# Attention scores as two one-pass products of split queries and keys, and the gate's Silu taken apart into exponentials, in a hybrid decoder layer

## The chip, the cores and the metric

One core of a Trainium2 chip runs the whole layer. The metric is the device time of one execution in microseconds (us); lower is better. The core has a tensor engine (TensorE, PE in the profile), a vector engine (DVE), ScalarE (ACT), GpSimd (POOL) and SyncE (SP), which here only issues transfers. Each engine works through its own queue in order; semaphores tie the queues together.

## The reference, cut to what matters

A sequence of 1024 tokens of width 1024 passes through a token mixer with three groups of heads, and then through a mixture of experts. Everything is float32. The parts that this case touches:

```
fq, fk, fv, ff, hq, hf, hi, hg, pu = split(h @ w_in)
F = cumsum(log_sigmoid(ff + bias))                     # one curve per attention head
logits[t, s] = q_t.k_s / 8 + F[t] - F[s]               # 6 heads of 64, s <= t
o_fox  = rms_norm(softmax(logits) @ v)                 # softmax over s
o_hgrn = rms_norm(recurrence(hq, hf, hi)) * silu(hg)   # 6 heads, 3 pairs
out    = concat(o_fox, o_hgrn, o_pool) @ w_out
```

## The kernel before, in words

Everything is written out by hand, engine by engine, in program order. The stages that matter here follow one another on TensorE.

The recurrence stage (about 228 to 425 us) interleaves two kinds of work in 23 slots, `for n in range(SLOTS + 1)` on every engine. In slot n TensorE computes half a block of the remaining input projections (128 rows by 512 tokens): first three blocks of queries (`B_FQ`), three of keys (`B_FK`), two of the pooling input (`B_PU`), three of the gate (`B_HG`), in two PSUM banks that alternate. Between the pieces of a projection it does one step of the recurrence for pair i of heads, seven slots a pair (`PER_PAIR`). Weights and activations of the projections are split into a rounded part and its remainder (`_hi`, `_lo`), and each product is three one-pass products (`proj_piece`).

`stage_half` copies a finished half block from PSUM into `stage`: ScalarE the first half of a block, the vector engine the second. SP spills `stage` to DRAM, `qk_rows` for queries and keys, `late_rows` for the rest, since the layout is channels by tokens and a block holds two heads.

The attention stage (431 to 569) takes 48 units, six heads of eight query blocks each. Unit n is head n // 8, block q = n % 8, with (q + 1) * 128 keys. `load_pair` has SP load a head's queries (`QA`) and keys (`KA`) into one of two buffers, 64 channels, with the curve F and rows of ones below them, so that one float32 product of all 128 rows gives q.k + F[t] - F[s]. TensorE then does, per turn of its loop:

```
fox_scores(n)          # into PSUM banks 0/1 or 2/3
fox_transpose(n - 1)   # of the exponentials of unit n-1
fox_values(n - 2)
```

The vector engine adds the mask to the last 128 keys and takes the maximum (`fox_max`); ScalarE takes the exponentials (`fox_prob`), copies transposes out (`fox_probT`) and outputs (`fox_out`). Once per head the two engines also do the normalization of a finished pair (`norm_square`, `norm_sum`, `norm_root`, `norm_scale`) and the turned heads' copies; `gated_heads` multiplies the recurrence's heads by the gate.

At unit 6 ScalarE loads the table of Silu, does one pass over the gate's 3072 columns, and loads the table of exponential and logarithm again. POOL computes the pooling meanwhile. The output projection follows, which waits (`wo_in`) for its weights `wo_a`, `wo_b` and for the modulation rows `mod`, all loaded by SP during the attention. The router and the experts come last, from about 740 us on; nothing of them is touched.

Of the kernel before, what the change touches and what calls it, by code (L numbers as in the profile page):

```python
# [43 lines left out]
P = 128  # L44
# [43 lines left out]
LEVELS = 5  # L88
USES = 9
# [43 lines left out]
def build(nc, a, out):  # L133
# [18 lines left out]
    qk_rows = nc.dram_tensor("qk_rows", [2, NH * HD, S], F32, kind="Internal").ap()  # L152
# [4 lines left out]
    with ExitStack() as ctx:  # L157
# [94 lines left out]
        QA = [put(f"QA{e}", [P, S], offset=r_at + 8192 * e) for e in range(2)]  # L252
        KA = [put(f"KA{e}", [P, S], offset=r_at + 8192 * e + 4096) for e in range(2)]
# [5 lines left out]
        f_neg = put("f_neg", [NH, S], offset=pt_at + 6 * 4096)  # L259
        ones_row = put("ones_row", [NH, S], offset=pt_at + AT_STAGE * 4096)  # L260
        stage = put("stage", [P, 2, HALF], offset=pt_at + AT_STAGE * 4096)
# [7 lines left out]
        qe = [put(f"qe{n}", [P, S], offset=pt_at + 4096 * b) for n, b in enumerate((7, AT_GATE))]  # L269
# [196 lines left out]
        def spill(b):  # L466

            if b < B_PU:
                i = (b - B_FQ) % PAIRS
                return qk_rows[(b - B_FQ) // PAIRS, P * i:P * (i + 1), :], qk_out  # L470
            return late_rows[b - B_PU], late_out
# [6 lines left out]
        def use(i, name):  # L478

            if name == "qe":  # L480
                return qe[i % 2][:], USES * i + 6
# [11 lines left out]
        def _(sp):  # L493
# [38 lines left out]
            for b in range(3, B_FQ + 3):  # L532
                if b == 5:

                    sp.wait_ge(f_up, 2)
                    sp.dma_start(f_rows[0], f_sum[:]).then_inc(rows_out, 16)
                    sp.dma_start(f_rows[1], f_neg[:]).then_inc(rows_out, 16)
                load_weights(b)

            for b in range(B_FQ, NB):  # L540
                rows, done = spill(b)
                sp.wait_ge(stage_act, b - B_FQ + 1)
                sp.dma_start(rows[:, 0:HALF], stage[:, 0, :]).then_inc(done[0], 16)
                if b + 3 < NB:
                    load_weights(b + 3)
                sp.wait_ge(stage_dve, b - B_FQ + 1)
                sp.dma_start(rows[:, HALF:S], stage[:, 1, :]).then_inc(done[1], 16)

            def load_pair(i):
                for e in range(2):  # L550
                    if i == 0:
                        sp.wait_ge(qk_rows_up, 2)
                    else:
                        sp.wait_ge(s_done, 16 * i - 8 + 8 * e)
                    head = slice(HD * (2 * i + e), HD * (2 * i + e + 1))
                    sp.dma_start(QA[e][0:HD, :], qk_rows[0, head, :]).then_inc(qk_in[e], 16)
                    sp.dma_start(KA[e][0:HD, :], qk_rows[1, head, :]).then_inc(qk_in[e], 16)
                    sp.dma_start(QA[e][HD + 1:HD + 2, :], f_rows[0, 2 * i + e:2 * i + e + 1, :])\
                        .then_inc(qk_in[e], 16)
                    sp.dma_start(KA[e][HD:HD + 1, :], f_rows[1, 2 * i + e:2 * i + e + 1, :])\  # L560
                        .then_inc(qk_in[e], 16)

            sp.wait_ge(rows_out, 32)
            for h in range(2):
                sp.wait_ge(qk_out[h], 32 * PAIRS)
            load_pair(0)
            sp.wait_ge(ho_mm, PAIRS)
            for h in range(2):
# [4 lines left out]
                .then_inc(late_in, 16)  # L573
            sp.wait_ge(mod_out, 16)
# [3 lines left out]
            load_pair(1)  # L578
            sp.dma_start(wo_a[:], wout_v[:, 0:6, :]).then_inc(wo_in, 16)
            sp.dma_start(X[:], x_v).then_inc(x_again, 16)  # L580
            sp.wait_ge(pooled_up, 2)
            sp.dma_start(wo_b[:], wout_v[:, 6:8, :]).then_inc(wo_in, 16)
            load_pair(2)
# [58 lines left out]
        def _(pe):  # L642
# [108 lines left out]
            def proj_slot(n, k0, k1):  # L751
# [4 lines left out]
                if k0 == 0:  # L756
                    pe.wait_ge(wt_lo, b + 1)
                    if n < 2:
                        pe.wait_ge(f_up, 1)
                    else:  # L760
                        pe.wait_ge((stage_act, stage_dve)[h], n // 2)
# [52 lines left out]
            def outputs(i):  # L814
# [4 lines left out]
                for c in range(T):  # L819
                    o = PS[:, 4 + c // 4, c % 4 * P:(c % 4 + 1) * P]  # L820
                    if c > 0:
                        mm(o, qe[i % 2][:, tokens(c)], states[:, c, :], start=True, stop=False)
# [23 lines left out]
            def fox_scores(n):  # L846
# [5 lines left out]
                if q == 0:  # L852
                    pe.wait_ge(qk_in[e], 64 * i + 64)
# [49 lines left out]
            pe.wait_ge(stage_act, SLOTS // 2)  # L903
            pe.wait_ge(stage_dve, SLOTS // 2)
# [22 lines left out]
            pe.wait_ge(wo_in, 48)  # L927
# [150 lines left out]
        def _(act):  # L1078
# [110 lines left out]

            def stage_half(b):  # L1190
                k = b - B_FQ
                act.wait_ge(proj_mm, 2 * b + 1)
                if k == 0:
                    act.wait_ge(f_up, 1)
                elif k <= 2 * PAIRS:
                    act.wait_ge(qk_out[0], 16 * k)
                else:
                    act.wait_ge(late_out[0], 16 * (k - 2 * PAIRS))
                A(stage[:, 0, :], PS[:, 6, :], ACT.Copy,
                  scale=float(HD) ** -0.5 if b < B_FK else 1.0).then_inc(stage_act, 1)  # L1200
# [16 lines left out]
            def decay_ends(i):  # L1217
                ends = b_sum[:, i, :].rearrange("p (c t) -> p c t", t=P)[:, :, P - 1]
                A(el[:, i % 2, :], ends, ACT.Exp)
                if i >= 2:  # L1220
                    act.wait_ge(ho_mm, i - 1)
                A(qe[i % 2][:], b_sum[:, i, :], ACT.Exp).then_inc(exp_up, 1)
# [23 lines left out]
            for n in range(SLOTS + 1):  # L1246
                i, u = divmod(n - 1, PER_PAIR)
                if n % 2 == 1:
                    stage_half(B_FQ + n // 2)
                elif n >= 2 and B_FQ + n // 2 + 1 < NB:  # L1250
# [78 lines left out]

            for n in range(UNITS + 2):  # L1330
# [116 lines left out]
        def _(v):  # L1447
# [116 lines left out]
            for b, (kind, i) in enumerate(FIRST):  # L1564
                weights_lo(b + 2)
                if b == 2:
# [5 lines left out]
                    V.tensor_scalar(f_neg[:], f_sum[:], -1.0, None, ALU.mult).then_inc(f_up, 1)  # L1572
                if kind == "f":
# [10 lines left out]

            def stage_half(b):
                k = b - B_FQ
                v.wait_ge(proj_mm, 2 * b + 2)
                if 1 <= k <= 2 * PAIRS:
                    v.wait_ge(qk_out[1], 16 * k)
                elif k > 2 * PAIRS:  # L1590
                    v.wait_ge(late_out[1], 16 * (k - 2 * PAIRS))
                V.tensor_scalar(stage[:, 1, :], PS[:, 7, :], float(HD) ** -0.5 if b < B_FK else 1.0,
                                None, ALU.mult).then_inc(stage_dve, 1)
# [52 lines left out]
            for n in range(SLOTS + 1):  # L1646
                i, u = divmod(n - 1, PER_PAIR)
                if n % 2 == 0 and n >= 2:
                    stage_half(B_FQ + n // 2 - 1)
# [22 lines left out]
            for rows in (QA[0], KA[0]):  # L1672
# [593 lines left out]
```

## Time and profile before

| | us |
|---|---|
| Median of 3 runs | 1359.86 (1359.26 to 1362.03) |
| The profiled execution | 1358.16 |
| Its span, first to last instruction | 1356.3 |
| TensorE busy in the span | 1214.1 (90%) |
| Vector engine busy | 872.4 (64%) |
| ScalarE busy | 697.5 (51%) |
| POOL busy | 394.0 (29%) |
| Mean granted clock of TensorE | 0.958 of full speed |

The profile is one execution. Busy time is that of an engine's own instructions; a matmul's end is modelled, and consecutive matmuls overlap by some 0.2 us in the rows, so a product's cost is read from start to start. "L863" is line 863 of the kernel before.

### The profile page before, as it was taken

What the parts mean: (1) busy time and instruction counts of PE and PEld (TensorE: products, weight loads), DVE (VectorE), ACT (ScalarE), POOL (GpSimd) and SP (SyncE); (2) the same over time, 40 slices, a digit from 0 to 9 for tenths busy, and PEclk for the clock granted to TensorE, in tenths of its full rate; (3) what the DMA queues carried; (4) which work ended last, traced back from release to release, by engine and by line L of the source; (5) the groups of instructions that cost most, each with busy time, mean ns of one, the idle gap of its engine ahead of it and who ended that gap; (6) DMA issues with size and microseconds to landing.
All of it is one profiled execution on the core that took longest, in us unless ns stands there. A gap on an engine that the chain in (4) does not pass through costs nothing.

```text
span 1356.3 us, 17840 instructions
## 1 busy us (share of the span) xinstructions
PE 1214.1 (90%) x6132; PEld 958.7 (71%) x6132; DVE 872.4 (64%) x1199; ACT 697.5 (51%) x966; POOL 394.0 (29%) x361
## 2 busy tenths in 40 slices
PE   2789899999998899999982799999999999999980
PEld 2679887787776677745552577788888888888860
DVE  5498733554444666411116488899999999999973
ACT  5411244424332655511111476778777778777752
POOL 5400100212121920043332133233444444333323
PEclk9879999999998999999986899999999999999995
DMA  9836212221204170021112999899777272626327
GB/s 309 269 124 217 94 31 68 66 63 55 63 31 155 49 280 17 0 96 78 62 63 76 364 368 382 312 344 335 247 247 247 62 241 51 235 61 210 99 47 263
DMA packets 110261, 216.50 MB, mean 160 GB/s; under 512 B 5114, under 2 KB 49242, under 8 KB 110082
## 3 DMA queue, kind: packets, MB, share of 16 engines
q1 hardware_dynamic: 100052, 180.01, 37.5%
q0 software_dynamic: 9488, 33.20, 10.1%
q10 hardware_dynamic: 672, 2.62, 0.5%
q8 instruction: 32, 0.52, 0.2%
q14 instruction: 17, 0.14, 0.0%
HBM read 180.10 MB, written 35.72 MB: 159 GB/s over the span
## 4 chain that ended last, share of the span: by engine, by line
PE 75%; DMA 11%; DVE 9%; ACT 2%; issue 2%; POOL 1%; SPq 1%; DVEq 0%; ACTq 0%; POOLq 0%
PE PS L968 8%; PE PS L1011 7%; PE PS L1010 7%; PE PS L1009 7%; PE PS L726 5%; DMA wg<-in_expert_w_gate 4%; PE PS L727 4%; PE PS L728 4%; PE PS L1025 4%; PE PS L1030 4%; PE PS L1026 4%; PE PS L888 3%; PE PS L863 3%; PE PS L778 3%; DVE ada_sum L1469 3%; DMA ada<-in_w_ada 2%
## 5 line engine op out<-in xcount | busy, mean ns | idle before, releaser
L1009 PE MATMUL PS<-w_hi,XT_hi 128*128 128x512 f32 x496 | 200.1, 403 | 7.9 <-DVE w_lo L1894 6.3
L1011 PE MATMUL PS<-w_hi,XT_lo 128*128 128x512 f32 x496 | 195.3, 394 | 0.0
L1010 PE MATMUL PS<-w_lo,XT_hi 128*128 128x512 f32 x496 | 194.9, 393 | 0.0
L2201 POOL TENSOR_TENSOR w_lo<-wu,w_hi 128x1024 fp32r<-128x1024 f32 x31 | 88.3, 2847 | 347.6 <-ACT w_hi L1392 347.6
L1894 DVE TENSOR_TENSOR w_lo<-wg,w_hi 128x1024 fp32r<-128x1024 f32 x124 | 146.1, 1221 | 17.2 <-ACT w_hi L1392 15.2
L1392 ACT ACTIVATE w_hi<-wu 128x1024 fp32r<-128x1024 f32 x124 | 131.3, 1062 | 44.3 <-PE PS L1030 32.8
L1894 DVE TENSOR_TENSOR w_lo<-wd,w_hi 128x1024 fp32r<-128x1024 f32 x124 | 148.4, 1219 | 1.3 <-ACT w_hi L1392 1.3
L1392 ACT ACTIVATE w_hi<-wg 128x1024 fp32r<-128x1024 f32 x124 | 124.5, 1060 | 30.8 <-DMA wg<-in_expert_w_gate 30.8
L1392 ACT ACTIVATE w_hi<-wd 128x1024 fp32r<-128x1024 f32 x124 | 124.0, 1064 | 1.2
L726 PE MATMUL PS<-hT_hi,w_t_hi 128*128 128x512 f32 x272 | 113.2, 416 | 2.9 <-DVE w_t_lo L1513 2.9
L1009 PEld LDWEIGHTS PS<-w_hi,XT_hi 128*128 128x128 f32 x496 | 94.1, 190 | 28.2 <-issue 4.8
L1894 DVE TENSOR_TENSOR w_lo<-wu,w_hi 128x1024 fp32r<-128x1024 f32 x93 | 108.3, 1221 | 8.8 <-ACT w_hi L1392 8.8
L1011 PEld LDWEIGHTS PS<-w_hi,XT_lo 128*128 128x128 f32 x496 | 93.7, 189 | 20.0
L727 PE MATMUL PS<-hT_lo,w_t_hi 128*128 128x512 f32 x272 | 107.6, 396 | 0.0
L728 PE MATMUL PS<-hT_hi,w_t_lo 128*128 128x512 f32 x272 | 107.6, 396 | 0.0
L1010 PEld LDWEIGHTS PS<-w_lo,XT_hi 128*128 128x128 f32 x496 | 94.0, 189 | 17.8
L1025 PE MATMUL PS<-w_hi,hidT_hi 128*128 128x512 f32 x248 | 96.8, 390 | 0.7 <-ACT hidT_hi L1421 0.7
L1026 PE MATMUL PS<-w_lo,hidT_hi 128*128 128x512 f32 x248 | 96.7, 390 | 0.0
L968 PE MATMUL PS<-wo_a,PT 128*128 128x512 f32 x192 | 85.0, 592 | 0.0
L1030 PE MATMUL PS<-w_hi,hidT_lo 128*128 128x512 f32 x248 | 76.9, 391 | 0.0
L2072 POOL TENSOR_TENSOR dk<-dk,PT 128x512 f32<-128x512 f32 x15 | 20.5, 1365 | 165.4 <-ACT dk L1205 97.9
L968 PEld LDWEIGHTS PS<-wo_a,PT 128*128 128x128 f32 x192 | 35.9, 190 | 42.6 <-issue 42.6
(318 smaller groups left out, 2358.7 us busy)
## 6 DMA issues: line engine op xcount, KB each, us to landing
wg<-in_expert_w_gate SPq DMA_DIRECT2D x16, 2048.0 KB, 14.8
wu<-in_expert_w_up SPq DMA_DIRECT2D x16, 2048.0 KB, 14.0
wd<-in_expert_w_down SPq DMA_DIRECT2D x16, 2048.0 KB, 15.1
ada<-in_w_ada SPq DMA_DIRECT2D x16, 1024.0 KB, 5.4
w_t<-in_w_in SPq DMA_DIRECT2D x17, 512.0 KB, 4.2
ada_first<-in_w_ada SPq DMA_DIRECT2D x8, 1024.0 KB, 10.6
X<-in_x SPq DMA_DIRECT2D x1, 4096.0 KB, 22.3
acc_rows<-X SPq DMA_DIRECT2D x8, 512.0 KB, 2.6
```

Source lines behind the costliest of these rows:

```text
L726: mm(o, hi[:, k, :], hT_hi[:, k, half], start=(k == 0), stop=False)
L727: mm(o, hi[:, k, :], hT_lo[:, k, half], start=False, stop=False)
L728: return mm(o, lo[:, k, :], hT_hi[:, k, half], start=False, stop=(k == K - 1))
L968: m = mm(PS[:, t % 2 * 2 + h, :], PT[:, k, tokens(t)], w[:, h * CH:(h + 1) * CH], start=(k == 3), stop=(k == 2))
L1009: mm(o, XT_hi[s][:, k, :], hi, start=(k == 0), stop=False)
L1010: mm(o, XT_hi[s][:, k, :], lo, start=False, stop=False)
L1011: m = mm(o, XT_lo[s][:, k, :], hi, start=False, stop=(k == K - 1))
L1025: mm(o, hidT_hi[:, k, :], w_hi[:, place(p), h, :], start=(k == 0), stop=False)
L1026: mm(o, hidT_hi[:, k, :], w_lo[:, place(p), h, :], start=False, stop=False)
L1030: m = mm(PS[:, 5 + h, :], hidT_lo[:, k, :], w_hi[:, place(p), h, :], start=False, stop=(k == FC - 1))
L1392: A(w_hi[:, place(p)], weights(c, s), ACT.Copy).then_inc(hi_up, 1)
L1894: return V.tensor_tensor(dst, src, hi.bitcast(F32), ALU.subtract)
```

## The change

Queries and keys are now kept split: ScalarE rounds a half block of the projection to `stage_hi`, the vector engine takes the remainder to `stage_lo` from the same PSUM bank, for both halves of each of the six blocks, and both are spilled (`hi_rows`, `lo_rows`). The curve F is split in the same way (`f_neg`, `f_low`); F[t], the same for all keys of a query, is left out of the logits, which the softmax does not notice. A unit's scores are two one-pass products into the same bank: `qa`, `ka` hold the rounded parts (64 rows) and two rows each for the curve and the ones; `qb`, `kb` hold remainder over rounded, and rounded over remainder, 128 rows.

Head 0 has its buffers where the recurrence's second score buffer and the log keys of two pairs were, and is loaded within the recurrence stage, ahead of the last three blocks' spills. Each head is loaded by itself (`load_head`, eight transfers). What overlaps those buffers, two sixths of `wo_a` and the modulation rows, is loaded at the end of head 4. One buffer (`qe`) of the recurrence is no longer doubled. The Silu becomes x times exp(-ln(1 + exp(-x))): nine passes of ScalarE over 1024 columns, one after each of nine units (`GATE_STEPS`), with no table load, and one product per pair on the vector engine.

```diff
+GATE_STEPS = (4, 5, 6, 10, 11, 12, 18, 19, 20)
...
-        QA = [put(f"QA{e}", [P, S], offset=r_at + 8192 * e) for e in range(2)]
-        KA = [put(f"KA{e}", [P, S], offset=r_at + 8192 * e + 4096) for e in range(2)]
+        q_at = [(mod_at + 16384, mod_at + 20480, pt_at + AT_LNK * 4096, pt_at + (AT_LNK + 1) * 4096),
+                (r_at, r_at + 4096, r_at + 8192, r_at + 12288)]
+        qa, ka, qb, kb = ([put(f"{name}{e}", [P, S], F32R, offset=q_at[e][n]) for e in range(2)]
+                          for n, name in enumerate(("qa", "ka", "qb", "kb")))
...
+            def load_head(h):
+                e, rows = h % 2, slice(HD * h, HD * (h + 1))
+                if h >= 2:
+                    sp.wait_ge(s_done, 8 * h - 8)
+                else:
+                    sp.wait_ge(qk_rows_up, h + 1)
+                for dst, src in ((qa[e][0:HD, :], hi_rows[0, rows, :]),
+                                 (ka[e][0:HD, :], hi_rows[1, rows, :]),
+                                 (ka[e][HD:HD + 1, :], f_rows[0, h:h + 1, :]),
+                                 (ka[e][HD + 1:HD + 2, :], f_rows[1, h:h + 1, :]),
+                                 (qb[e][0:HD, :], lo_rows[0, rows, :]),
+                                 (qb[e][HD:P, :], hi_rows[0, rows, :]),
+                                 (kb[e][0:HD, :], hi_rows[1, rows, :]),
+                                 (kb[e][HD:P, :], lo_rows[1, rows, :])):
+                    sp.dma_start(dst.bitcast(F32), src).then_inc(qk_in[e], 16)
...
+                if b == B_HG - 1:
+                    for h in range(2):
+                        sp.wait_ge(qk_out[h], 64 * PAIRS)
+                    load_head(0)
+
+            load_head(1)
             sp.wait_ge(ho_mm, PAIRS)
...
+            load_head(2)
+            sp.dma_start(wo_a[:, 2:6, :], wout_v[:, 2:6, :]).then_inc(wo_in, 16)
+            sp.dma_start(X[:], x_v).then_inc(x_again, 16)
+            load_head(3)
+            load_head(4)
+            sp.wait_ge(pooled_up, 2)
+            sp.dma_start(wo_b[:], wout_v[:, 6:8, :]).then_inc(wo_in, 16)
+            load_head(5)
+            sp.wait_ge(s_done, UNITS - 8)
+            sp.dma_start(wo_a[:, 0:2, :], wout_v[:, 0:2, :]).then_inc(wo_in, 16)
...
-                    m = mm(PS[:, n % 2 * 2 + c, 0:u], QA[e][:, tokens(q)],
-                           KA[e][:, 512 * c:512 * c + u], start=True, stop=True)
+                    keys = slice(512 * c, 512 * c + u)
+                    mm(PS[:, n % 2 * 2 + c, 0:u], qa[e][0:HD + 2, tokens(q)], ka[e][0:HD + 2, keys],
+                       start=True, stop=False)
+                    m = mm(PS[:, n % 2 * 2 + c, 0:u], qb[e][:, tokens(q)], kb[e][:, keys],
+                           start=False, stop=True)
...
+            def stage_split(b, h):
+                k = b - B_FQ
+                act.wait_ge(proj_mm, 2 * b + h + 1)
+                if k == 0:
+                    act.wait_ge(f_up, 1)
+                else:
+                    act.wait_ge(qk_out[h], 32 * k)
+                A(stage_hi[:, h, :], PS[:, 6 + h, :], ACT.Copy,
+                  scale=float(HD) ** -0.5 if b < B_FK else 1.0).then_inc(stage_act, 1)
...
+            def gate_step(m):
+                g, kind = m // 3, m % 3
+                x, s = PT[:, AT_GATE + g, :], PT[:, AT_ON + g, :]
+                act.wait_ge(late_in, 32)
+                if kind == 0:
+                    A(s, x, ACT.Exp, scale=-1.0).then_inc(silu_up, 1)
+                    return
+                act.wait_ge(silu_up, m)
+                if kind == 1:
+                    A(s, s, ACT.Ln, bias=1.0).then_inc(silu_up, 1)
+                else:
+                    A(s, s, ACT.Exp, scale=-1.0).then_inc(silu_up, 1)
...
-                if n == 6:
-                    table(SILU_SET)
-                    act.wait_ge(late_in, 32)
-                    gates = PT[:, AT_GATE:AT_GATE + PAIRS, :].rearrange("p b e -> p (b e)")
-                    A(gates, gates, ACT.Silu).then_inc(silu_up, 1)
-                    table(LN_EXP_SET)
+                if n in GATE_STEPS:
+                    gate_step(GATE_STEPS.index(n))
...
+            def stage_split(b, h):
+                k = b - B_FQ
+                v.wait_ge(stage_act, 2 * k + h + 1)
+                if k > 0:
+                    v.wait_ge(qk_out[h], 32 * k)
+                V.scalar_tensor_tensor(stage_lo[:, h, :], PS[:, 6 + h, :],
+                                       float(HD) ** -0.5 if b < B_FK else 1.0,
+                                       stage_hi[:, h, :].bitcast(F32), ALU.mult,
+                                       ALU.subtract).then_inc(stage_dve, 1)
...
+            def ones_rows(e):
+                m = V.memset(qa[e][HD:HD + 2, :].bitcast(F32), 1.0)
+                m.then_inc(qk_rows_up, 1)
...
+                if n >= 1 and split_slots(n - 1):
+                    stage_split(B_FQ + (n - 1) // 2, (n - 1) % 2)
+                elif n % 2 == 0 and n >= 2:
+                    stage_half(B_FQ + n // 2 - 1)
+                if n == 2 * PER_PAIR + 2:
+                    v.wait_ge(ho_mm, PAIRS - 1)
+                    ones_rows(0)
...
-                v.wait_ge(silu_up, 1)
+                if half == 0:
+                    v.wait_ge(silu_up, 3 * x + 3)
+                    step(V.tensor_tensor(PT[:, AT_GATE + x, :], PT[:, AT_GATE + x, :],
+                                         PT[:, AT_ON + x, :], ALU.mult))
```

The first place is the vector engine at the end of the recurrence's pair 0, slot 7. `scores` is the buffer of the recurrence's masked copies, `states` its running states, `dk` the decays of the next pair. Before:

```order
L1637 SCALAR_TENSOR_TENSOR states<-states,el,PS 64x64 x12
L1615 MEMSET waited 128x1
L1616 COPY_PREDICATED scores_130<-pair_mask,PS 128x2x512
L1615 MEMSET waited 128x1
L1616 COPY_PREDICATED scores_130<-pair_mask,PS 128x2x512
L1551 TENSOR_SCALAR minus_mid<-PT 128x8
```

And now:

```order
L1704 SCALAR_TENSOR_TENSOR states<-states,el,PS 64x64 x12
L1644 SCALAR_TENSOR_TENSOR stage_lo<-PS,stage_hi 128x512
L1682 MEMSET waited 128x1
L1683 COPY_PREDICATED scores_137<-pair_mask,PS 128x2x512
L1682 MEMSET waited 128x1
L1683 COPY_PREDICATED scores_137<-pair_mask,PS 128x2x512
L1602 TENSOR_SCALAR minus_mid<-PT 128x8
```

The remainder's pass, which waits for ScalarE's `stage_hi`, stands ahead of the masked copies and of `minus_mid`, for which ScalarE's exponentials of pair 1 wait.

The second place is SP's queue around the loads of the attention's first heads. Before, behind the last spill of the recurrence stage:

```order
L547 DMA late_rows<-stage 128x512 [waits stage_dve]
L556 DMA QA_116<-qk_rows 64x1024 [waits qk_out1,qk_rows_up,qk_out0,rows_out]
L557 DMA KA_118<-qk_rows 64x1024
L558 DMA QA_116<-f_rows 1x1024
L560 DMA KA_118<-f_rows 1x1024
L556 DMA QA_117<-qk_rows 64x1024 [waits qk_rows_up]
```

And now, some slots earlier:

```order
L562 DMA late_rows<-stage 128x512 [waits stage_dve]
L579 DMA qa_116<-hi_rows 64x1024 [waits qk_rows_up,qk_out1,qk_out0]
L579 DMA ka_118<-hi_rows 64x1024
L579 DMA ka_118<-f_rows 1x1024 x2
L579 DMA qb_120<-lo_rows 64x1024
L579 DMA qb_120<-hi_rows 64x1024
L579 DMA kb_122<-hi_rows 64x1024
L579 DMA kb_122<-lo_rows 64x1024
L562 DMA late_rows<-stage 128x512 [waits stage_act]
```

Head 0's loads moved ahead of the spills of the last three blocks (the last row is the first of these); head 1's stand where head 0's stood.

The third place is ScalarE's queue in the attention's head 0, from the output copy (`OF`) of one unit on. Before, at unit 6:

```order
L1301 ACTIVATE OF<-PS 128x65 [waits pv_done]
L1085 ACT_TABLE_LOAD
L1348 ACTIVATE PT<-PT 128x3072 [waits late_in]
L1085 ACT_TABLE_LOAD
L1287 ACTIVATE probT<-PS 128x512 [waits pv_done,t_done]
L1296 ACTIVATE prob<-PS,nmax 128x1024 [waits t_done,max_up]
```

And now, at units 4 and 5:

```order
L1343 ACTIVATE OF<-PS 128x65 [waits pv_done]
L1377 ACTIVATE PT<-PT 128x1024 [waits late_in]
L1329 ACTIVATE probT<-PS 128x512 [waits pv_done,t_done]
L1338 ACTIVATE prob<-PS,nmax 128x768 [waits t_done,max_up]
L1343 ACTIVATE OF<-PS 128x65 [waits pv_done]
L1356 ACTIVATE norm_r<-norm_ms 128x16 [waits ms_up]
L1358 ACTIVATE norm_r<-norm_r 128x16 [waits act_step]
L1381 ACTIVATE PT<-PT 128x1024 [waits silu_up,late_in]
```

The block of three became single passes, and the wait for the gate's load (`late_in`) moved two units forward.

## Rows read from the trace of the kernel before

**Rows 1.** Stage window of the attention: busy time by engine, granted clock, DMA share, GB/s.

```profile
431.00:569.00 138.00, 130.62 (x833) 102.26 (x834) 79.08 (x143) 78.81 (x165) 41.35 (x28) 0.97 0.32 112
```

**Rows 2.** Groups in 228 to 425: busy, mean ns, idle before and releasers.

```profile
L778 PE MATMUL PS<-dk 64*128 64x128 f32 x480 | 34.9, 284 | 4.1 <-DVE scores L1616 2.0 <-POOL dk L2072 2.0
...
L1592 DVE TENSOR_SCALAR stage<-PS 128x512 f32<-128x512 f32 x11 | 7.6, 692 | 73.4 <-PE PS L728 73.4
...
L1199 ACT ACTIVATE stage<-PS 128x512 f32<-128x512 f32 x11 | 6.5, 594 | 57.5 <-PE PS L728 57.5
```

**Rows 3.** Timeline at the seam: start, length, engine, instruction, idle before and releaser.

```profile
424.85 1.02 ACT L1241 ACTIVATE HO<-PS 128x1024 f32<-128x1024 f32 x1 [10.08 <-PE PS L824]
...
430.80 1.62 PE L863 MATMUL PS<-KA,QA 128*128 128x128 f32 x4 [5.98 <-DMA KA<-f_rows]
```

**Rows 4.** The chain at the seam, in order of time: start, length, what.

```profile
425.18 0.51 SPq L556
...
427.27 3.40 DMA KA<-f_rows
```

**Rows 5.** Window behind the first score, columns as in rows 1.

```profile
431.00:437.00 6.00, 5.67 (x15) 3.05 (x16) 2.17 (x6) 2.92 (x7) 0.00 (x0) 0.52 1.02 350
```

**Rows 6.** Timeline, TensorE: the scores of unit 0 of heads 1 to 3.

```profile
449.78 0.41 PE L863 MATMUL PS<-KA,QA 128*128 128x128 f32 x2
...
477.20 0.41 PE L863 MATMUL PS<-KA,QA 128*128 128x128 f32 x2
...
498.75 0.41 PE L863 MATMUL PS<-KA,QA 128*128 128x128 f32 x2
```

**Rows 7.** Timeline, TensorE, head 3: scores (L863) and transposes (L875).

```profile
504.86 0.84 PE L863 MATMUL PS<-KA,QA 128*128 128x384 f32 x2
...
507.30 0.55 PE L875 MATMUL PS<-ident,prob 128*128 128x128 f32 x3 [0.29 <-ACT prob L1296]
...
511.78 0.71 PE L875 MATMUL PS<-ident,prob 128*128 128x128 f32 x5
...
516.47 1.91 PE L863 MATMUL PS<-KA,QA 128*128 128x512 f32 x4
...
518.22 0.93 PE L875 MATMUL PS<-ident,prob 128*128 128x128 f32 x7
...
526.41 0.84 PE L863 MATMUL PS<-KA,QA 128*128 128x384 f32 x2
```

**Rows 8.** Timeline, TensorE: one-pass products of a projection.

```profile
204.76 0.40 PE L726 MATMUL PS<-hT_hi,w_t_hi 128*128 128x512 f32 x1
205.00 0.40 PE L727 MATMUL PS<-hT_lo,w_t_hi 128*128 128x512 f32 x1
```

**Rows 9.** Timeline, ScalarE, head 3: exponentials of units 2 and 3.

```profile
506.66 0.58 ACT L1296 ACTIVATE prob<-PS,nmax 128x384 f32<-128x384 f32 x1 [0.33 <-DVE nmax L1684]
...
508.57 0.70 ACT L1296 ACTIVATE prob<-PS,nmax 128x512 f32<-128x512 f32 x1
```

**Rows 10.** Groups in 425 to 572, columns as in rows 2.

```profile
L1684 DVE TENSOR_REDUCE nmax<-PS 128x1 f32<-128x1024 f32 x6 | 7.3, 1224 | 0.2
...
L1348 ACT ACTIVATE PT<-PT 128x3072 f32<-128x3072 f32 x1 | 2.8, 2768 | 0.0
...
L1085 ACT ACT_TABLE_LOAD x2 | 2.6, 1283 | 0.0
```

**Rows 11.** Transfers issued in 420 to 600: KB, median us from issue to landing.

```profile
PT<-late_rows SPq DMA_DIRECT2D x1, 1536.0 KB, 7.8
```

**Rows 12.** Timeline at the end of the recurrence's pair 0, three engines.

```profile
286.00 2.53 DVE L1616 COPY_PREDICATED scores<-pair_mask,PS 128x1024 f32<-128x1024 uint32 x2
...
286.76 0.60 ACT L1199 ACTIVATE stage<-PS 128x512 f32<-128x512 f32 x1 [8.58 <-PE PS L728]
...
288.66 0.35 ACT L1162 ACTIVATE dk<-ln_k,PT 128x64 f32<-128x64 f32 x1 [1.30 <-DVE minus_mid L1551]
...
295.05 1.16 PE L778 MATMUL PS<-dk 64*128 64x128 f32 x16
```

More of the change, by code:

```diff
@@ L533, in _ @@
                 if b == 5:
-                    sp.wait_ge(f_up, 2)
-                    sp.dma_start(f_rows[0], f_sum[:]).then_inc(rows_out, 16)
-                    sp.dma_start(f_rows[1], f_neg[:]).then_inc(rows_out, 16)
+                    sp.wait_ge(f_up, 3)
+                    sp.dma_start(f_rows[0], f_neg[:].bitcast(F32)).then_inc(rows_out, 16)
+                    sp.dma_start(f_rows[1], f_low[:].bitcast(F32)).then_inc(rows_out, 16)
                 load_weights(b)
-            for b in range(B_FQ, NB):
[L541 to L566, printed above, removed]
+            def spill_split(b, h):
+                rows, k = slice(P * ((b - B_FQ) % PAIRS), P * ((b - B_FQ) % PAIRS + 1)), (b - B_FQ) // PAIRS
+                cols = slice(HALF * h, HALF * (h + 1))
+                sp.wait_ge(stage_act, 2 * (b - B_FQ) + h + 1)
+                sp.dma_start(hi_rows[k, rows, cols], stage_hi[:, h, :].bitcast(F32))\
+                    .then_inc(qk_out[h], 16)
+                sp.wait_ge(stage_dve, 2 * (b - B_FQ) + h + 1)
+                sp.dma_start(lo_rows[k, rows, cols], stage_lo[:, h, :].bitcast(F32))\
+                    .then_inc(qk_out[h], 16)
@@ new lines, in spill_late @@
+            def spill_late(b, h):
+                sp.wait_ge(*staged(2 * (b - B_FQ) + h))
+                sp.dma_start(late_rows[b - B_PU, :, HALF * h:HALF * (h + 1)], stage[:, h, :])\
+                    .then_inc(late_out[h], 16)
+            def load_head(h):
[13 more added lines that the diff above has]
+                    sp.dma_start(dst.bitcast(F32), src).then_inc(qk_in[e], 16)
@@ L567, in _ @@
+            sp.wait_ge(rows_out, 32)
+            for b in range(B_FQ, NB):
+                for h in range(2):
+                    (spill_split if b < B_PU else spill_late)(b, h)
+                    if h == 0 and b + 3 < NB:
+                        load_weights(b + 3)
+                if b == B_HG - 1:
+                    for h in range(2):
+                        sp.wait_ge(qk_out[h], 64 * PAIRS)
+                    load_head(0)
+            load_head(1)
             sp.wait_ge(ho_mm, PAIRS)
@@ L821, in outputs @@
                     if c > 0:
[L822 removed]
+                        mm(o, qe[:, tokens(c)], states[:, c, :], start=True, stop=False)
                     for e in range(2):
@@ L902, in _ @@
             pe.wait_ge(consts, 1)
-            pe.wait_ge(stage_act, SLOTS // 2)
-            pe.wait_ge(stage_dve, SLOTS // 2)
+            for n in range(SLOTS - 2, SLOTS):
+                pe.wait_ge(*staged(n))
             pe.wait_ge(ho_out, PAIRS)
@@ L1671, in _ @@
             v.wait_ge(proj_mm, 2 * NB)
-            for rows in (QA[0], KA[0]):
-                step(V.memset(rows[HD:P, :], 0.0))
-                m = V.memset(rows[HD:HD + 2, :], 1.0)
-            m.then_inc(qk_rows_up, 1)
+            ones_rows(1)
             def fox_max(n):
@@ L2085, in _ @@
                 G_.tensor_tensor(d, d, PT[:, AT_HO + i, :], ALU.mult).then_inc(rq_up, 1)
-            pool.wait_ge(proj_mm, 2 * NB)
-            for rows in (QA[1], KA[1]):
-                step(G_.memset(rows[HD:P, :], 0.0))
-                m = G_.memset(rows[HD:HD + 2, :], 1.0)
-            m.then_inc(qk_rows_up, 1)
             pool.wait_ge(late_in, 32)
```

79 lines of the change are left out of this document (39 added, 40 removed).

## The prediction, made before the changed kernel had run

> **What bounds the kernel now.** The stage windows come first [rows 1]: in the attention (431 to 569) TensorE is busy for 130.62 of 138 us, and in the recurrence ahead of it it waited only 4.1 us for its products [rows 2]. So in both an edit counts by what it does to TensorE's own queue. Between them lies a gap: the first score starts at 430.80 after 5.98 us of idling, while ScalarE's copy of the recurrence's last product, the other thing that it needs, began at 424.85 and took 1.02 [rows 3]. The chain names what fills the gap [rows 4]: head 0's four loads, issued from 425.18 on, the last of them 3.40 us in landing. Then the clock [rows 5]: 0.52 granted from 431 to 437, in the main the lower of its two levels, 1.2 GHz, after that idling.
>
> Inside the attention I read the start of unit 0 of each head [rows 6]: 449.78, 477.20, 498.75. An ordinary head takes 21.55 us; head 1, in which ScalarE does the whole gate step, 27.42.
>
> One ordinary head is followed unit by unit [rows 7]. TensorE's order is: scores of unit n, transposes of n-1, values of n-2. The scores of unit 7 take from 516.47 to the transposes at 518.22: 1.75 us for 1024 keys. The transposes of unit 2 start 2.44 us after its scores and wait for the exponentials. So TensorE is nearly full, but around it runs a loop (scores, mask and maximum, exponentials, transposes) that is nearly as long.
>
> **The change, part by part.**
>
> *Scores.* 1024 keys cost 1.75 us. In the projections a one-pass product of 512 columns starts 0.24 us after the one before [rows 8]. Two of these per 512 keys make 0.95 of the 1.75. A head has 4608 keys in its eight units, so by width its scores fall from 7.9 to 4.3 us, and I take 4.4, since the narrowest will not scale all the way: 3.5 less, 21 over six heads. No one-pass product under 384 columns runs in the trace of before. Bounds: full scaling by columns, or no gain at 128 and 256 columns, which gives back 0.6 us a head; I stay by the first, the nearer to [rows 8].
>
> What of the 3.5 survives I worked out by writing the head down again from S(2), unit 2's scores, with each engine in its order and the durations of [rows 7, 9, 10] (maximum 1.22 at 1024 keys and less in proportion; exponentials 0.58 at 384 keys, 0.70 at 512). Starts of the transposes of units 2, 4 and 6 and of the next S(2), from S(2): before 2.4, 6.9, 13.4, 21.55; after 2.15, 6.2, 11.5, 19.6. Up to unit 5 the transposes now wait for exponentials. For unit 3 ScalarE's own row sets the start (exponentials of 2, output copy, square, probT copy: 506.66 to 508.57 [rows 9], then 0.70), which begins only 0.3 us sooner; for unit 5 the vector engine's norm sum does. TensorE idles some 2 us a head. So 1.95 us a head remain, 1.6 in the last, which has no successor: 11.4 together. Bounds: 6 (1 a head, if the two other engines' rows are tighter than I wrote them) and 21.
>
> *Entry.* Head 0's load now goes out in the last third of the recurrence (order rows below the diff), with two rows of ones to set. So ScalarE's copy, done at 425.87, releases the first score: 426.0 for 430.80, 4.8 us less (4 to 5). TensorE then idles about 1 us instead of 6, so I expect the full clock: the first 6 us of head 0 ran at about half. Part of that was waiting for other engines anyway; I take 2.5 (1 to 3).
>
> *Gates.* Gone are two table loads of 1.28 and a pass of 2.77 [rows 10] in one block of ScalarE, and with them head 1's excess over an ordinary head, 27.42 - 21.55 = 5.9 us. In their place stand nine passes over 1024 elements, about 1.05 each (a third of 2.77 plus the fixed part), and three products on the vector engine. Where ScalarE's row sets the start (units 2 to 4 of heads 1 and 2) the passes cost 1.1 a head in the same tally; in head 0 (units 4 to 6) 0.4. Together 2.6 (1 to 5). The products hide beside TensorE's values of the unit with most keys; uncovered they would be 1.2 each, 3.6.
>
> The Trainium skill's "ScalarE: Activation LUTs", section "What ACT_TABLE_LOAD costs", has about 2.7 us for a load; the row has 1.28. By the page's figure the two loads would be 5.4, some 2.8 more would go, and the sum would be 1338. The row decides.
>
> *The gates' load.* ScalarE meets it at unit 4 now, not 6, and behind the 1.5 MB of head 1. Before, its first part landed 7.8 us after issue [rows 11]. I reckon with issue at about 425.6, eight issues of 0.5 behind the last projection, and 9 us: 435, where the pass is ready for it at 434. With the second part 1.5 us (0 to 4).
>
> *Staging in the recurrence.* For the q and k blocks ScalarE now writes both halves and the vector engine the remainders of both: twelve slots of 0.59 + 0.69 [rows 2], where each engine had six. The bank is needed again only after the next slot's work, some 8 us. What is not covered is the vector engine's order: at odd slots it now first waits for the projection, then does its masked copies. At the end of pair 0 [rows 12] these began at 286.00; ScalarE's staging starts at 286.76, so with 0.6 and 0.7 they would follow at about 288.1. The next pair's exponentials, released at 288.66, move by 2.2, POOL's product with them, and TensorE's at 295.05, which now starts just behind that, waits about 1.2. Where the split of the weights stands ahead of masked copies that TensorE waits for, 0.6 comes on top, twice. Sum 2.3 (1 to 6, the upper end if five more slots wait the 0.69 of the added remainder).
>
> The rows of ones for head 0 make the vector engine wait about 5 us for pair 1's outputs; behind it stand one weight split and one level's subtractions, both needed more than a slot later, so nothing; 5 us if that cover is gone. The twelve more spills and the head loads on SP stand behind waits that were there before: nothing, or at most the 0.5 of an issue each.
>
> *Sum.* 11.4 + 4.8 + 2.5 + 5.9 - 2.6 - 1.5 - 2.3 = 18.2 us off. The profiled execution of before took 1358.16 us (its span 1356.3), the median is 1359.86. The sum gives 1340.0 from the one and 1341.7 from the other; I say 1341.
>
> **The rivals.**
>
> 1. *The loop, not TensorE, sets the head.* Waiting for exponentials eats the scores' gain: 1 us a head survives, and the gates cost 5. Then 6 + 4.8 + 2.5 + 5.9 - 5 - 1.5 - 2.3 = 10.4 off: 1349. For it: such a wait at unit 2 is there already [rows 7]. Against: from unit 6 on nothing lets TensorE go. Chance 0.16.
>
> 2. *The scores' gain survives almost whole*, the other engines moving forward with it: 21 instead of 11.4: 1331. Against it speaks ScalarE's row at units 2 and 3 [rows 9], which shorter scores do not shorten. 0.09.
>
> 3. *Staging lands on the path*: twelve slots of 1.28 us, 15 instead of 2.3: 1354. Against: the 4.1 us of waiting [rows 2]. 0.04.
>
> 4. *Slower: the head loads.* Each head now needs eight loads, six of them of half the partitions. If they land one after another at the 3.40 us that the chain shows for a small one [rows 4], a set takes 27 us where a head takes 19.6, and each of heads 1 to 5 comes 7.6 late: 38 in all, 1379. It decides from 23.3 us a set (19.6 + 18.2 / 5). Against: four loads issued from 425.18 on were there at 430.67, and 1.5 MB landed in 7.8 [rows 4, 11]. 0.04. The Trainium skill's "DMA: Bandwidth & Descriptors", section "Rules for kernel authors", says that two transfers to disjoint halves of the partitions serialize, which is how these are cut; by that rule the set is the sum of its parts, and the rows make that sum some 8 us.
>
> 5. *The scores gain nothing*: the one-pass form is no cheaper with these operands. 11.4 is gone, 1352. Against: [rows 8]. 0.03.
>
> **How the numbers follow.** The forecast has 0.64, from 1336 to 1347. The range takes in rival 1 and the near half of 2: 1333 to 1351, which leaves about 2 in 10. 0.2% is 2.7 us, about what a measurement of this kernel can tell from no change. Slower is rival 4 and a little for two costs at their upper ends together: 0.05; within 0.2%, such a pair without rival 4: 0.02; faster 0.93.
>
> **What would show it.** The first score about 1 us behind ScalarE's last copy of the recurrence, and no stretch at 1.2 GHz after it; scores of 1024 keys in 0.95 us; heads without gates 19.5 to 20 us apart, with gates about 20.7; TensorE's waits for exponentials grown to some 12 us in total; the recurrence 2 to 3 us longer, with a wait ahead of pair 1's first products. It would be wrong if a head stays above 21 us (rival 1), if TensorE waits for a load at a head's first score (rival 4), or if ScalarE stands still at the first gate pass for more than 4 us.

## The result, and the profile after

The changed kernel took 1352.76 us (median of 4 runs, 1350.14 to 1354.89) where the kernel before took 1359.92: a ratio of 0.9944, 95% interval 0.9923 to 0.9964. Measured once more, 11 runs gave 1355.96 (1349.53 to 1358.74) against 1359.65: 0.9966 (0.9953 to 0.9979). So it is faster, by 4 to 7 us and not by 18, outside the range given (1333 to 1351). Those 11 runs lie 9.2 us apart, the 16 of the kernel before in the same session 4.1; in two later sessions the kernel before had 7.0 (11 runs) and 5.2 (9 runs).

Stage windows of the changed kernel: the attention (busy us of PE, of its weight loads (PEld), of DVE, ACT and POOL, granted clock, DMA share, GB/s), and five stretches of 2 us inside it:

```profile
430.00:569.00 139.00, 123.35 (x843) 109.68 (x844) 86.41 (x150) 84.24 (x176) 42.21 (x28) 0.90 0.49 147
...
432.00:434.00 2.00, 1.91 (x8) 1.41 (x8) 1.02 (x3) 0.76 (x3) 0.00 (x0) 0.50 1.02 229
446.00:448.00 2.00, 2.00 (x12) 2.00 (x11) 1.08 (x2) 1.78 (x3) 1.98 (x1) 0.50 0.00 0
466.00:468.00 2.00, 2.00 (x11) 1.90 (x10) 1.91 (x2) 1.85 (x5) 1.92 (x2) 0.50 1.02 406
490.00:492.00 2.00, 2.00 (x10) 1.90 (x10) 0.47 (x2) 1.85 (x5) 0.00 (x0) 0.50 0.00 0
510.00:512.00 2.00, 1.62 (x13) 1.39 (x13) 1.21 (x4) 1.37 (x5) 0.00 (x0) 1.00 0.44 174
```

The granted clock over the stage fell from 0.97 [rows 1] to 0.90. Four times it is at 0.50, the lower level of 1.2 GHz, while TensorE is busy for 1.91 to 2.00 of the 2 us. From 501 on it is at 1.00.

The first score of each head, to be set against [rows 6]:

```profile
430.30 0.30 PE L894 MATMUL PS<-ka,qa 66*128 66x128 f32 x1 [1.42 <-ACT HO L1281]
...
452.77 0.31 PE L894 MATMUL PS<-ka,qa 66*128 66x128 f32 x1
...
477.15 0.31 PE L894 MATMUL PS<-ka,qa 66*128 66x128 f32 x1
...
501.07 0.31 PE L894 MATMUL PS<-ka,qa 66*128 66x128 f32 x1
...
520.59 0.31 PE L894 MATMUL PS<-ka,qa 66*128 66x128 f32 x1
...
540.49 0.31 PE L894 MATMUL PS<-ka,qa 66*128 66x128 f32 x1
```

The length of a head, from its first score to that of the next:

| | head 0 | 1 | 2 | 3 | 4 |
|---|---|---|---|---|---|
| before, us | 18.98 | 27.42 | 21.55 | 21.54 | 22.13 |
| after | 22.47 | 24.38 | 23.92 | 19.52 | 19.90 |
| forecast | 16.4 | 20.7 | 20.7 | 19.6 | 19.6 |

(Head 0's forecast follows from the terms: 18.98 - 1.95 - 2.5 + 0.4 + 1.5.) Heads 3 and 4, without gate passes, came as forecast. Heads 0 to 2 take 70.8 us together, 2.8 more than before (67.95). All of the miss in the attention is there. The waits of TensorE in them (start, length, group, and in brackets the idle time before it and what ended it):

```profile
445.34 1.54 PE L908 MATMUL PS<-ident,prob 128*128 128x128 f32 x6 [3.15 <-ACT prob L1338]
...
462.36 0.55 PE L908 MATMUL PS<-ident,prob 128*128 128x128 f32 x3 [2.34 <-ACT prob L1338]
...
465.32 1.12 PE L908 MATMUL PS<-ident,prob 128*128 128x128 f32 x4 [1.33 <-ACT prob L1338]
...
486.34 0.55 PE L908 MATMUL PS<-ident,prob 128*128 128x128 f32 x3 [1.06 <-ACT prob L1338]
...
489.30 1.11 PE L908 MATMUL PS<-ident,prob 128*128 128x128 f32 x4 [1.32 <-ACT prob L1338]
```

Each of the low stretches begins at such a wait or just behind it, and during it the same transposes of unit 3 take 1.12 us instead of 0.66. Behind the first wait stands ScalarE's first gate pass, which waits for a load; behind the second the vector engine's gate product. ScalarE's timeline:

```profile
442.96 1.06 ACT L1377 ACTIVATE PT<-PT 128x1024 f32<-128x1024 f32 x1 [3.18 <-DMA PT<-late_rows]
```

The pass waits for `late_in` to reach 32, a count that two loads raise by 16 each: the gate's, 1536 KB, and behind it the pooling input's, 1024 KB. Their transfers (KB, us from issue to landing):

```profile
PT<-late_rows SPq DMA_DIRECT2D x1, 1536.0 KB, 10.3
PT<-late_rows SPq DMA_DIRECT2D x1, 1024.0 KB, 12.2
```

Issued at 430.12 and 430.69, the gate was there at 440.4 and the pooling input at 442.9. ScalarE was ready at 439.78. So about 0.6 of its 3.18 us were for the gate, and the other 2.5 for rows that the pass does not read. No run gave the gate a count of its own.

The gate product, in the vector engine's timeline:

```profile
457.14 2.96 DVE L1791 TENSOR_TENSOR PT<-PT 128x1024 f32<-128x1024 f32 x1
```

The product took 2.96 us where I had 1.2, while POOL was multiplying two tensors of its own (456.67 to 459.02); the two later ones took 1.70 and 1.21. The Trainium skill's "SBUF — State Buffer", section "SBUF: two separate sides", says that a vector instruction with two inputs in SBUF and a POOL instruction that reads SBUF need the same pair of ports, held for a whole instruction by whichever came first. Behind POOL's products of two tensors these lengths agree with it: here and in six other profiles the vector engine's product ended 1.07 to 1.09 us after POOL's instruction. Started while POOL scaled one tensor (TENSOR_SCALAR), which reads SBUF too, it took 1.21 to 1.27 us in ten of eleven cases, as if alone; there the rows differ from the page, and they decide.

In the recurrence the waits grew from 4.1 [rows 2] to 6.0 us, 1.9 more for the 2.3 forecast. But behind one of them that was there before (2.00 us, for POOL) the clock fell:

```profile
L808 PE MATMUL PS<-dk 64*128 64x128 f32 x480 | 35.5, 288 | 6.0 <-DVE scores L1683 3.0 <-POOL dk L2145 3.0
```

```profile
361.86 1.78 PE L808 MATMUL PS<-dk 64*128 64x128 f32 x16 [2.00 <-POOL dk L2145]
```

The same 16 products take 1.16 at full clock. The recurrence's last products began at 428.32 instead of 424.26, 4.06 us later. Of this, 0.58 stood already at the recurrence's first products (237.64 for 237.06), 1.9 are the waits, and 1.6 the fall: with the gate's load first (below), where the clock did not fall there, the recurrence is 1.60 us shorter.

### The profile page after: what moved, and what is told of

The parts are those of the page before. It is cut to its first block, busy times and chain, and to the rows that moved or that the text cites. A ratio compares the mean times of both kernels' runs of the same rounds, so it can differ in the third digit from the quotient of the medians.

```text
span 1353.1 us, 17907 instructions
## 1 busy us (share of the span) xinstructions
PE 1207.0 (89%) x6132; PEld 967.7 (72%) x6132; DVE 880.5 (65%) x1207; ACT 702.9 (52%) x978; POOL 391.8 (29%) x357
## 4 chain that ended last, share of the span: by engine, by line
PE 70%; DMA 12%; DVE 10%; ACT 3%; issue 3%; POOL 1%; SPq 1%; DVEq 0%; ACTq 0%; POOLq 0%
PE PS L1001 8%; PE PS L1044 7%; PE PS L1043 7%; PE PS L1042 7%; PE PS L756 5%; DMA wg<-in_expert_w_gate 5%; PE PS L757 4%; PE PS L758 4%; PE PS L1058 4%; PE PS L1063 4%; PE PS L1059 4%; DVE ada_sum L1520 3%; PE PS L808 3%; DMA ada<-in_w_ada 3%; PE PS L921 2%
```

## The experiments

My theory after this, C: each wait of TensorE of a microsecond or more can be followed by a stretch at 1.2 GHz, and the gate passes, the product and the late loads opened such waits. The rivals: the waits alone, at full clock (L), falls by chance (R), other work of those heads (O). Theories that belong to one experiment alone are named there. Times are medians, ratios are to the kernel before in the same session; "heads" are the lengths of heads 0, 1, 2.

**The same kernel again** (no edit).

> The changed kernel once more, nothing edited. Theory C (each wait of TensorE of a microsecond or more in heads 0 to 2 is followed by a stretch at the lower clock, and that is where the expected gain went): the median again near 1352.8, and the low stretches at the same places, behind the waits at the first score, at unit 5 of head 0 and at units 2 and 3 of heads 1 and 2. Rival R (the clock falls by chance, not behind the waits): about the same median, but low stretches at other places or other in number.

1355.96 us. The low stretches came at the seam, behind the gate's load and in heads 1 and 2 again, but not at just the same waits: one behind a wait of 1.87 for unit 7 of head 1, none behind 0.69 and 1.34 at units 2 and 3 of head 2, and one in head 4 behind a wait of 0.98, where the first profile had none behind 0.97. Heads 22.00, 22.93, 23.91, and head 4 21.43. So a wait makes the fall possible, not certain: C, with a part of R. The 2.00 us wait of the recurrence, which all 14 profiles of this study have, was followed by the lower clock in 5 of them.

**No gates.**

```
-                if n in GATE_STEPS:
-                    gate_step(GATE_STEPS.index(n))
...
-                    v.wait_ge(silu_up, 3 * x + 3)
-                    step(V.tensor_tensor(PT[:, AT_GATE + x, :], ...
+                    v.wait_ge(late_in, 32)
```

> Leaves out the nine exponential and logarithm passes and the three products, so that the recurrence's heads are multiplied by the raw gate. Theory C: heads 0 to 2 take about 18, 20 and 20 us instead of 22.5, 24.4 and 23.9, no low stretch in heads 1 and 2: some 13 us less than the changed kernel, near 1340. Rival L (the passes cost only their own share of ScalarE's row, my 2.6 plus 1.5 for the load): near 1349. Rival O (the pooling on POOL and the head loads slow heads 0 to 2): near 1352, the heads as slow as before.

The kernel leaves out the passes and the products. 1343.40 us, 0.9876 (0.9859 to 0.9893). Heads 16.84, 19.65, 19.99, and no low stretch in heads 1 and 2: C, and O is out. From the first score to the last transposes 117.31 us, against 129.74 in the profile of the repeat: the gates cost 12.4 us there, where my terms had 2.6 + 1.5.

**Filler on TensorE.**

```
+FILL = {5: 8, 10: 8, 11: 4, 18: 3, 19: 4}
...
+                if n - 1 in FILL:
+                    pe.wait_ge(ptb, copied_b(n - 2))
+                    for _ in range(FILL[n - 1]):
+                        mm(PS[:, 5, :], qb[n // 8 % 2][:, 0:P], kb[n // 8 % 2][:, 0:512], ...
```

> The changed kernel with 27 more one-pass products of 512 columns, some 6.3 us of extra work on TensorE, put ahead of the transposes that wait (unit 5 of head 0: 8, units 2 and 3 of heads 1 and 2: 8, 4, 3, 4); they write a free PSUM bank and nothing reads them. Theory C (the lower clock follows TensorE's waiting): fewer or shorter low stretches in heads 0 to 2, and the kernel 3 to 8 us faster than the changed kernel although it does more. Rival R (the clock falls by chance or by something else): no faster, and up to 3 slower, since the filler can outlast a wait.

1345.83 us, 0.9897 (0.9877 to 0.9918). Here are the windows of the three stretches that were low in the changed kernel, and one filled wait of TensorE (unit 2 of head 1, eight filler products and the transposes behind them):

```profile
444.00:452.00 8.00, 8.00 (x68) 7.41 (x67) 5.06 (x10) 5.67 (x11) 7.52 (x7) 1.00 0.61 136
460.00:470.00 10.00, 9.12 (x71) 8.20 (x69) 9.53 (x13) 6.72 (x14) 9.51 (x8) 1.00 1.02 408
470.00:492.00 22.00, 20.21 (x151) 17.65 (x148) 17.38 (x28) 15.23 (x32) 13.46 (x10) 1.00 0.40 94
```

```profile
455.01 1.99 PE L948 MATMUL PS<-kb,qb 128*128 128x512 f32 x8
456.85 0.49 PE L909 MATMUL PS<-ident,prob 128*128 128x128 f32 x3
```

In these windows the clock is at 1.00 throughout, and heads are 18.96, 21.51, 21.67. Where no filler stands in the attention it still fell: at the seam, and behind a wait of 0.95 us in head 4, which took 22.82. A kernel with 6.3 us more work for TensorE is 6 to 9 us faster by the ratios, and its interval lies below that of both measurements of the changed kernel. That speaks for C against L and R: in heads 0 to 2 the lower clock cost, by one profile of each, 6.7 us (68.84 - 62.14, against the repeat) to 8.6 (70.77 - 62.14). What the passes, the product and the load cost at full clock is 62.14 - 56.48 (no gates) = 5.7, near my 4.1.

**The gate's load first.**

```
-            load_head(1)
             sp.wait_ge(ho_mm, PAIRS)
...
+            load_head(1)
             load_head(2)
```

> The loads of gate and pooling input go out ahead of head 1's eight loads. Theory C: ScalarE's 3.2 us at unit 4 and TensorE's wait behind it go, and with them the stretch at the lower clock in units 5 and 6, another 3: near 1347. Rival L: only the 3.2, near 1349.6. Rival Q (head 1's loads, now later, hold up unit 8): 1352 or more, with TensorE waiting for a load at head 1's first score.

1347.09 us, 0.9920 (0.9906 to 0.9935). Heads 18.29, 20.35, 22.77; TensorE's wait at unit 5 shrank from 3.15 and 2.35 to 1.41, no load is waited for at head 1's first score, and in the attention the seam's low stretch alone is left. The time is C's, but more than the one stretch went: in this profile the waits of 1.33 and 1.32 us in heads 1 and 2 were not followed by a fall, which the theory does not say. Head 2 is long at full clock: a wait of 1.59 us for unit 7 of head 1 stands in it, behind a product of the normalization that took 2.74 us beside POOL.

**Early scores.**

```
-            pe.wait_ge(ho_out, PAIRS)
             for n in range(UNITS + 2):
...
+                if n == 1:
+                    pe.wait_ge(ho_out, PAIRS)
                 if 1 <= n <= UNITS:
                     fox_transpose(n - 1)
```

> TensorE's wait for ScalarE's last copy of the recurrence (1.42 us of idling) stands ahead of the first transposes instead of the first scores, which don't touch those banks. Theory C: no idling of more than a microsecond at the seam, full clock in head 0's first units: 1.4 plus 2 to 2.5, near 1349. Rival L: the first transposes are paced by mask, maximum and exponentials anyway, so at most 1.4 less: 1351.5 to 1352.8, and the low stretch stays.

1351.48 us, 0.9940 (0.9927 to 0.9953): not to be told from the changed kernel's first measurement, and just touching the repeat's interval. The window where that had 0.50, and what became of the gain, in TensorE's timeline:

```profile
432.00:434.00 2.00, 1.61 (x13) 1.39 (x13) 1.14 (x3) 1.62 (x4) 0.00 (x0) 1.00 1.00 227
```

```profile
429.12 0.30 PE L908 MATMUL PS<-ident,prob 128*128 128x128 f32 x1 [1.00 <-ACT prob L1339]
...
443.43 1.54 PE L908 MATMUL PS<-ident,prob 128*128 128x128 f32 x6 [5.35 <-ACT prob L1339]
```

The seam's low stretch is gone, as C had it, and ScalarE comes to its first gate pass sooner and stands there 3 us longer (5.39 for 2.39 in the repeat). TensorE's wait grew with it from 2.35 to 5.35, and the clock fell behind that wait as it had before. So the time is L's, though not for L's reason. In the eight profiles with the 1.42 us wait at the seam the clock fell in all eight.

**Both together.** (The last two edits.)

> Both edits together: gate and pooling loads ahead of head 1's, and the first scores not behind ScalarE's last copy. Theory C: the entry's gain was eaten by the wait for the gate's load when made alone (its wait grew from 2.35 to 5.35 us), and is kept now: no low stretch from 427 to 447, first score near 426 and head 1's at 443 to 444, 3 to 5 us less than with the load's edit alone (1347.1): 1343. Rival L: the loads still bound head 0 and only 1 us is left: 1346.

1347.48 us, 0.9923 (0.9898 to 0.9948): L's number, nothing gained on the load's edit alone. The reason is in ScalarE's timeline:

```profile
439.10 1.06 ACT L1378 ACTIVATE PT<-PT 128x1024 f32<-128x1024 f32 x1 [3.69 <-DMA PT<-late_rows]
```

The gate was issued at 427.41, ahead of head 1's loads, and took 7.2 us to land: it was there at 434.6, before ScalarE was ready at 435.41. The pooling input, issued at 427.83, took 11.2 and came at 439.0, and the pass waits for both. By these rows it would not have waited at all for the gate alone, an estimate that no run tests.

**The Silu in one block again.**

```
-                if n in GATE_STEPS:
-                    gate_step(GATE_STEPS.index(n))
+                if n == 6:
+                    table(SILU_SET)
+                    ...
+                    A(gates, gates, ACT.Silu).then_inc(silu_up, 1)
+                    table(LN_EXP_SET)
```

> The gate's Silu as before the change, one block at unit 6 with two table loads, no products; the split scores and everything else stay. By the prediction's terms (5.9 for the block, 2.6 and 1.5 for pieces and load) it should be 1.8 us slower than the changed kernel. Theory C (pieces cost 13 us with the clock): the block costs one wait of 3 to 4 us and one low stretch, 7 to 8, so it is about 5 us faster than the changed kernel: near 1350.

1345.43 us, 0.9906 (0.9884 to 0.9928). Heads 16.93, 26.06, 19.43: 62.4 instead of 68.8 to 70.8. The block's excess is 26.06 - 19.43 = 6.6, as the prediction had it (5.9); it is one wait, 3.90 us, and one low stretch. (At the seam and in head 4 the clock fell as well.) The interval lies below the repeat's and just touches the first measurement's. So the pieces, where this change put them and with what they wait for, cost more than the block that they replace; the rest of the change carries the gain.

**The remainder pass behind the masked copies.**

```
+                late = n >= 1 and split_slots(n - 1) and n % 2 == 1
...
                     if u == 5:
                         carry_states(i)
+                if late:
+                    stage_split(B_FQ + (n - 1) // 2, (n - 1) % 2)
```

> At the odd slots the vector engine's remainder pass stands behind its masked copies, middle and carries instead of ahead of them. Theory S (my staging term is the order of this pass): the waits that grew or are new in the recurrence (1.43 for 1.01, 0.96 and 0.57) go back, TensorE's stage 2 us shorter, the total 2 us less. Rival B (the passes cost the same wherever they stand, since projections wait for the bank): no gain, a wait for the staged block instead.

1351.26 us, 0.9948 (0.9930 to 0.9966): not to be told from the changed kernel. The group of the recurrence's products:

```profile
L808 PE MATMUL PS<-dk 64*128 64x128 f32 x480 | 34.9, 284 | 5.0 <-DVE scores L1683 3.0 <-POOL dk L2148 2.0
```

5.0 us of waits for 6.0: the one ahead of pair 1's first products (0.96) went, the growth at two others stayed. S holds for that one wait.

**The gate passes at units 5 to 7**, with both edits from above, and the product at unit 0 of the next head.

```
-GATE_STEPS = (4, 5, 6, 10, 11, 12, 18, 19, 20)
+GATE_STEPS = (5, 6, 7, 13, 14, 15, 21, 22, 23)
...
+                if 1 <= h <= PAIRS and q == 0:
+                    v.wait_ge(silu_up, 3 * h)
+                    step(V.tensor_tensor(PT[:, AT_GATE + h - 1, :], ...
```

> Loads of the gate first, early scores, and the nine passes after units 5, 6 and 7 of heads 0 to 2 (at the units with most keys, where TensorE has the longest work) instead of 4 to 6 and 2 to 4; the vector engine's product stands at unit 0 of the next head. Theory C (the passes cost through the waits that they open at narrow units): heads 0 to 2 near 17, 19.7 and 20, as without gates, 10 to 12 us less than the changed kernel: 1342 to 1344. Rival P (the passes cost wherever they stand, since ScalarE's row is full): no better than with the two first edits alone, 1347.

1342.90 us, 0.9883 (0.9865 to 0.9901): C's number, 4.6 below the same without the move (1347.48; the two intervals overlap slightly), and faster than both kernels. Heads 19.14, 19.86, 20.95, and no low stretch in the attention, although four waits of 1.45 to 1.92 us are left there: once more a wait alone does not decide. One of them, new, 1.92 us, stands at head 1's first score, for the last of its eight loads, which now go out later:

```profile
446.39 0.30 PE L894 MATMUL PS<-ka,qa 66*128 66x128 f32 x1 [1.92 <-DMA kb<-lo_rows]
```

**The same, with the remainder pass behind.**

> The same, and the remainder pass behind the masked copies at odd slots of the recurrence. 1 us less than without it, as that edit alone took the 0.96 us wait ahead of pair 1's first products: 1341 to 1343. Rival: its gain alone (some 3 us in the median) was the scatter of the clock; no difference.

1342.56 us, 0.9873 (0.9854 to 0.9892): no difference that can be told, though the 0.96 us wait is gone.

**The same, with filler.** (`FILL = {10: 2, 18: 2, 26: 2, 34: 2, 35: 3, 42: 2}`.)

> The same again, with 13 filler products (3 us of extra work) ahead of the transposes of unit 2 in heads 1 to 5 and of unit 3 in head 4, where a wait of 0.7 to 1 us is left. Theory C: such waits are sometimes followed by the lower clock (head 4 took 19.9 us in some profiles, 21.4 to 22.8 in others), so head 4 takes 19.9 each time, the runs scatter less and the median falls by 1 to 2. Rival R: no effect, or the filler's own 3 us on top where it outlasts the waits.

1341.74 us (1341.18 to 1343.21), 0.9874 (0.9857 to 0.9892). Head 4 took 19.90, and four runs lie within 2.0 us; but the median is not to be told from the two before it, so this one leaves it open whether filler pays on top.

**One product per score.**

```
-                    mm(PS[...], qa[e][0:HD + 2, tokens(q)], ka[e][0:HD + 2, keys], start=True, stop=False)
-                    m = mm(PS[...], qb[e][:, tokens(q)], kb[e][:, keys], start=False, stop=True)
+                    m = mm(PS[...], qa[e][0:HD + 2, tokens(q)], ka[e][0:HD + 2, keys], start=True, stop=True)
```

> Leaves out the second product of each score (remainders against rounded parts); all else as in the changed kernel. If TensorE's own row set the time of a head, heads 3 and 4 would take 2.2 us less (19.5 to 17.3, half of the scores' 4.4). By the prediction's tally of the loop about half of it is lost in waits for the exponentials: 18.3. If the loop alone sets it (rival 1 of the prediction): 19.5 still, with TensorE's waits 2.2 us longer.

1351.53 us, one run. Head 3's and head 4's first scores:

```profile
496.67 0.31 PE L894 MATMUL PS<-ka,qa 66*128 66x128 f32 x1
...
515.43 0.31 PE L894 MATMUL PS<-ka,qa 66*128 66x128 f32 x1
```

Head 3 takes 18.76 for 19.52: 0.76 of the 2.2 us survives, between the tally's half and nothing. (Head 4 took 21.32, with a low stretch in it, and shows nothing here.) TensorE's waits for exponentials in the attention were 7.2 us before, 14.9 in the changed kernel, 20.1 here. From here on the loop sets most of a head's time, by this one head.

## Why the prediction was wrong

By its own steps, from the traces (profiled execution 1358.16 before, 1354.89 after):

- *Scores*, right. The tally of an ordinary head had the transposes of units 2, 4 and 6 and the next scores of unit 2 at 2.15, 6.2, 11.5 and 19.6 us after the scores of unit 2. In head 3:

```profile
507.81 0.48 PE L894 MATMUL PS<-ka,qa 66*128 66x512 f32 x1
...
509.21 0.55 PE L908 MATMUL PS<-ident,prob 128*128 128x128 f32 x3 [0.69 <-ACT prob L1338]
...
513.27 0.77 PE L908 MATMUL PS<-ident,prob 128*128 128x128 f32 x5
...
517.54 0.48 PE L894 MATMUL PS<-ka,qa 66*128 66x512 f32 x1
...
518.56 0.93 PE L908 MATMUL PS<-ident,prob 128*128 128x128 f32 x7
```

  The scores of unit 2 began at 507.01, so 2.20, 6.26, 11.55, and 19.50 to the next (526.51). Scores of 1024 keys take 517.54 to 518.56 = 1.02 (0.95 said, 1.75 before [rows 7]). The narrowest gained nothing: 128 keys take 0.25 (501.07 to 501.32, and 498.75 to 499.00 before), so the scaling by columns was somewhat too kind there.
- *Entry*, right: from the start of the recurrence's last products to the first score 1.98 us instead of 6.54, 4.6 less for 4.8.
- *Full clock at the entry* (2.5): failed. I took 1 us of idling for harmless after having seen the fall only behind 6 us. 1.42 us had the same effect; the low stretch stayed.
- *Gates* (2.6) and *the gates' load* (1.5): the step that failed most. The waits were of the forecast kind, 5.7 us at full clock for 4.1. The product fell under POOL, and the two loads were complete at 442.9 instead of 435: they were issued at 430.12, not 425.6, behind a recurrence 4 us longer, and the second took 12.2 us to land where I had 9 for both (before the change it took 9.9). What was missing in the sum is the 7 to 9 us of lower clock that those waits brought. Together 12.4 instead of 4.1, by the run without gates.
- *The Silu block* (5.9): right, 6.6.
- *Staging* (2.3): right as a wait (1.9), with the predicted one ahead of pair 1 at 0.96 for 1.2. The fall at 362, 1.6 us, was not in the sum; with the 0.58 from ahead of the stage they make the 4.06.

Together: recurrence 4.1 later, entry 4.6 gained, attention 133.88 to 130.11 = 3.8 gained instead of 15.7, and 1.1 lost behind it: 3.2, against 18.2. The sign was right. Rival 1 (1349) came nearer to the time, by luck: it had a head without gates shrink by 1 us, and heads 3 and 4 shrank by 2.0 and 2.2.

## What to carry to other kernels

A wait on TensorE is not paid once. Where an edit turns a full TensorE into one with waits of 1 to 3 us, price each wait with a possible stretch at half clock behind it, or put the work that opens it where TensorE has its longest own work. A wait that is removed at one place goes to the next late thing: ask what that is before counting the gain. And look at what a wait counts: a semaphore shared by two loads makes the first user of either wait for both.

## What was not expected of the hardware

TensorE's granted clock fell to 0.50 behind waits as short as 0.95 to 1.42 us, always at the seam (8 profiles of 8 with 1.42 us), sometimes elsewhere (5 of 14 behind the same 2.00 us; 4 of 11 behind the 0.95 to 0.98 us at unit 3 of head 4). What decides it is open. Falls that come and go would spread the times of the runs; that they are behind the 9.2 us is not shown. The Trainium skill's "TensorE: Matmul & The Clock Gate", section "A second HAM failure mode: psum-queue depth-cycling", tells of short idling between groups of matmuls that makes the clock go back and forth; the four low windows above agree, in that the clock fell to 0.50 and came back each time. Work that nobody needs, put into the waits, made the kernel faster.
